# A streaming encoder step on 8 cores: late w_ada quarters used two groups later, and unread products in TensorE's waits

### What is the reference?

```python
mod = (jax.nn.silu(c) @ w_ada[l] + b_ada[l])[:, None, :]      # 1024 x 6144
sh_m, sc_m, g_m, sh_f, sc_f, g_f = jnp.split(mod, 6, axis=-1)
h = rmsnorm(x, norm_mix_w[l]) * (1.0 + sc_m) + sh_m
mix, ... = parallel_mixer(h, ...)                             # z, xbc, dt, q, k, v = split(h @ w_in)
x = x + g_m * mix
h = rmsnorm(x, norm_ffn_w[l]) * (1.0 + sc_f) + sh_f
f, ffn_new = conv_ffn(h, ...)                                 # h @ w_up, conv, silu(gate) * val, @ w_down
x = x + g_f * f
```

### What was edited?

The first 20 late quarters are used up to two groups later, with their loads placed behind units to match. `fill(n)` issues n fp32 products of the identity with 384 constant columns into bank 5; nothing reads them, and the next use of the bank starts afresh. Ten fills stand in the first stage and four around the last two sums of squares ahead of the FFN.

```diff
-        LATE_BEHIND = [5] * 5 + [6] * 2 + [7] * 3 + [8] * 9 + [9] + [10] + [11] * 3 + [14] * 3 + [15] + [17] * 4
-        LATE_AFTER = [8, 9, 10, 11, 11, 12, 13, 13, 14, 15, 15, 16, 17, 18, 19, 20,
-                      20, 21, 22, 22, 25, 26, 27, 28, 30, 31, 32, 32, 33, 35, 35, 36]
+        LATE_BEHIND = [5] * 3 + [6] * 2 + [7] * 2 + [8] * 12 + [9] + [10] + [11] * 3 + [14] * 3 + [15] + [17] * 4
+        LATE_AFTER = [10, 11, 11, 12, 13, 13, 14, 15, 15, 16, 17, 17, 18, 19, 20, 20,
+                      21, 21, 22, 22, 25, 26, 27, 28, 30, 31, 32, 32, 33, 35, 35, 36]
...
+            def fill(n):
+
+                for i in range(n):
+                    pe.matmul(PS[:, 5, 128:512], C("ident"), CONST[:, 0:384], start=True, stop=True)
+
             first_ada(0)
+            fill(3)
             ada_sum(0)
+            fill(6)
             first_ada(1)
+            fill(1)
             first_units(0)
             ada_sum(1)
...
             sum_sq(KT - 2, "x2_sq", 4, "x2_sums")
+            fill(1)
             sum_sq(KT - 1, "x2_sq", 4, "x2_sums")
+            fill(3)
```

### What does the profiler show before the change?

How to read it: one execution, slowest core, us unless ns; L and a number is a source line. 1 busy time by engine, 2 the same in 40 slices (tenths; PEclk the granted TensorE clock), 3 DMA queues, 4 the chain that set the end, 5 groups by cost and what they waited for, 6 DMA issues and landing times.

```text
span 527.8 us, 9086 instructions; the slowest of 8 cores (520.3 to 527.8 us)
## 1 busy us (share of the span) xinstructions
PE 471.3 (89%) x3257; PEld 409.3 (78%) x3257; DVE 214.1 (41%) x458; ACT 163.1 (31%) x442; POOL 59.0 (11%) x41
## 2 busy tenths in 40 slices
PE   0658989499999899999999999889799999999993
PEld 0326778398888888898888756579799999999992
DVE  1356549605551111232120374733546565551111
ACT  2464463204222221302303133442143434340001
POOL 0040023200200111132333301000000000000000
PEclk9977999699999999999999997999999999999998
DMA  8999101535647354470425212928987878784001
GB/s 231 332 310 339 48 2 41 158 121 168 233 127 237 116 200 119 160 240 1 149 91 170 103 39 62 320 89 261 358 297 250 260 252 274 245 256 151 1 1 47
DMA packets 25420, 90.50 MB, mean 171 GB/s; under 512 B 3228, under 2 KB 6256, under 8 KB 24096
## 3 DMA queue, kind: packets, MB, share of 16 engines
q1 hardware_dynamic: 24896, 88.67, 51.2%
q0 software_dynamic: 480, 1.24, 0.6%
HBM read 88.05 MB, written 1.85 MB: 170 GB/s over the span
## 4 chain that ended last, share of the span: by engine, by line
PE 77%; DVE 7%; DMA 6%; ACT 5%; issue 3%; SPq 1%; DVEq 0%; ACTq 0%
PE PS L517 32%; PE PS L511 6%; PE PS L512 6%; PE PS L513 6%; DMA x_T<-x_t 3%; PE PS L787 3%; PE PS L539 3%; PE PS L788 3%; PE PS L789 3%; DVE conv_acc L1112 2%; PE PS L824 2%; PE PS L505 2%; DMA weights_raw<-weights 2%; PE PS L843 1%; DMA w_ada_late<-w_ada 1%
## 5 line engine op out<-in xcount | busy, mean ns | idle before, releaser
L517 PE MATMUL PS<-ffn_in,tail_weights 128*128 128x150 f32 x704 | 92.1, 293 | 2.4 <-DVE ffn_in L1340 2.4
L517 PEld LDWEIGHTS PS<-ffn_in,tail_weights 128*128 128x128 f32 x704 | 91.5, 192 | 2.9 <-issue 2.9
L511 PE MATMUL PS<-h_hi,weights_hi 128*128 128x348 f32 x240 | 81.8, 341 | 4.0 <-DVE h_lo L1068 4.0
L512 PE MATMUL PS<-h_lo,weights_hi 128*128 128x348 f32 x240 | 78.6, 327 | 0.0
L513 PE MATMUL PS<-h_hi,weights_lo 128*128 128x348 f32 x240 | 78.4, 327 | 0.0
L1643 POOL TENSOR_TENSOR weights_lo<-weights_raw,weights_hi 128x1024 fp32r<-128x1024 f32 x18 | 45.5, 2529 | 193.8 <-ACT weights_hi L1397 193.8
L511 PEld LDWEIGHTS PS<-h_hi,weights_hi 128*128 128x128 f32 x240 | 46.4, 193 | 17.0 <-issue 17.0
L512 PEld LDWEIGHTS PS<-h_lo,weights_hi 128*128 128x128 f32 x240 | 46.6, 194 | 0.0
L513 PEld LDWEIGHTS PS<-h_hi,weights_lo 128*128 128x128 f32 x240 | 46.3, 193 | 0.0
L517 PE MATMUL PS<-g_T,tail_weights 128*128 128x148 f32 x352 | 45.4, 289 | 0.0
L517 PEld LDWEIGHTS PS<-g_T,tail_weights 128*128 128x128 f32 x352 | 44.7, 190 | 0.0
(11 more groups left out here) (269 smaller groups left out, 622.4 us busy)
## 6 DMA issues: line engine op xcount, KB each, us to landing
tail_weights<-weights SPq DMA_DIRECT2D x74, 512.0 KB, 5.0
w_ada_late<-w_ada SPq DMA_DIRECT2D x32, 512.0 KB, 4.9
weights_raw<-weights SPq DMA_DIRECT2D x28, 512.0 KB, 6.2
w_ada<-w_ada SPq DMA_DIRECT2D x4, 2048.0 KB, 26.0
x_T<-x_t SPq DMA_DIRECT2D x4, 1044.0 KB, 12.9
k_cache_T<-k_cache_t SPq DMA_DIRECT2D x1, 1024.0 KB, 6.1
v_cache_rows<-v_cache SPq DMA_DIRECT2D x1, 1024.0 KB, 9.6
x_own_T<-x_t SPq DMA_DIRECT2D x1, 600.0 KB, 13.3
```

What stands on the lines that cost most here:

```text
L511: pe.matmul(out, wh[:, ws], hi, start=start, stop=False)
L512: pe.matmul(out, wh[:, ws], lo, start=False, stop=False)
L517: return pe.matmul(out, raw_slot(n)[:, i * P:(i + 1) * P], v, start=start, stop=stop)
```

### How fast was the old version?

| | |
|---|---|
| time, median of 3 runs | 529.24 us (528.79 to 530.05) |
| profiled execution | 529.35 us, span of its slowest core 527.8 us |
| PE busy / DVE / ACT / POOL | 471.3 / 214.1 / 163.1 / 59.0 us |
| chain that ended last | PE 77%, DVE 7%, DMA 6%, ACT 5%, issue 3% |
| fp32 product of 348 columns, L524 | 554 ns mean of its records |
| late quarter, issue to landing | 3.6 / 4.9 / 8.1 us (least, median, most) |
| granted clock of the 8 cores | 0.963 to 0.976 |

### What was predicted before the run?

TensorE was taken to bound the kernel where the change acts (77% of the chain of waits). Terms 10.5 - 0.8 + 2.4 + 0.6 = 12.7 us gave 516.5 us; 0.8 us taken back made 517.3 us, range 514.5 to 521.5.

### Faster or slower?

Change in run time: -1.2%.

The changed kernel took 522.55 us (521.54 to 525.93), beside 530.05 us for the kernel before in the same comparison: ratio 0.9877, 95% interval 0.9843 to 0.9911, so 6.5 us faster (4.7 to 8.3). The forecast was 517.3 us, with a range of 514.5 to 521.5. Every ratio here leaves out disturbed runs, of which the median of 530.05 us counts two (553.4 and 555.03 us); without them the kernel before has a median of 529.24 us. The profiled execution took 522.29 us; its slowest core is core 4, with a span of 520.7 us. Lines of the file stand 8 to 10 further down than before.

The account below looks back on a forecast made before the run.

Parts of the forecast that it names:

- The wait for the first quarter and its clock: First late quarter: TensorE's 7.5 us wait and 3.0 us of half clock behind it would go, 10.5 us gained.
- The loss of 0.8 us as small waits: Quarters 17 and 19: one group, about 4.9 us of work, against a 4.9 us landing; 0.8 us comes back.
- The second allowance: Whole kernel: 0.8 us taken back for work of other engines that becomes last to arrive once TensorE runs ahead.
- The first stage, 2.4 us: Ahead of 32 us and at the first units: fills hold the clock, 2.4 us gained and carried down the serial chain.
- The 0.8 us at the small sums: First stage: with three fills in the gap, the small sums take 0.9 us instead of 1.84.
- The FFN, 0.6 us: FFN start: the 2.4 us wait stays, filled; the first unit at half clock ends 0.6 us sooner.

### Why was the prediction wrong: the loads behind the moved quarters?

The change made the kernel 6.5 us faster (ratio 0.9877, interval 0.9843 to 0.9911); 11.9 us had been forecast. The direction was right; the size fell outside the range, and one term explains most of it.

**The main cause of the outcome** is the later use of the late w_ada quarters (512 KB loads, used one or two groups of products later), and what the loads behind them took back. The move alone, without fills, took 0.9888 of the time before (5.9 us less). It removed a wait of 5.3 to 7.5 us for the first quarter and the half clock behind it. Some 60 us later, loads that TensorE and ScalarE need arrived late: the wait for the B rows, which ScalarE copies for TensorE's first product on the SSD state, rose from 1.3 to 3.3 us in the mean of the cores, 1.4 us for a later quarter were new, and on six of the eight cores the clock fell to 1.2 GHz behind them. With four quarters cut to a quarter of their bytes and nothing else changed, both waits (but for 0.4 us on one core) and the clock loss vanished, and the kernel took 0.9760 of the time before, 6.2 us less than the changed kernel.

**The wait for the first quarter and its clock, forecast at 10.5 us: right for the core it was read from.** From the copy of h_own, which frees the buffers of the quarters, until TensorE was ready for the B rows, that core took 83.1 us; with the light loads all cores took 72.2 to 72.3 us. That is 10.9 us. In the mean of the cores it is 9.1 us (81.3 to 72.2): 6.2 us of wait and 2.9 us of clock.

**The loss of 0.8 us as small waits: the step that failed.** The prediction set one group of work, 4.9 us, against the median landing of one quarter, 4.9 us. That median hides the bursts: in the kernel before, the six loads issued from 161.3 to 166.7 us took 4.9 to 8.1 us. With its full loads the changed kernel needed 1.7 us more than with the light ones up to the B rows (73.9 and 72.2 us), 2.0 us more than the kernel before for the wait there (3.3 and 1.3 us), and 1.8 us more behind it, at half clock (67.6 and 65.8 us). So 5.5 us were lost, not 0.8, and 3.6 of the 9.1 us were left: from the copy of h_own to the last late quarter the cores took 148.4 us before and 144.8 us after. From 148.7 us on seven loads of 512 KB were issued in 6.4 us; the last, the twelfth weight unit (unit 11), landed 11.21 us after its issue, where it had taken 8.07 us. Who needed unit 11 was not TensorE but ScalarE, which splits it and only then copies the B rows, and TensorE waited 3.9 us for those. The second allowance, 0.8 us for other engines that come last once TensorE runs ahead, pointed at the right kind of loss without looking for it. The row was there to read: in the kernel before, TensorE already waited for the B rows, 1.8 us on the core that was read and 0.4 to 1.8 us on all eight, so that path had no slack at all. The Trainium skill's page "DMA: Bandwidth & Descriptors" (Queues, rings and completion order) says that each DMA engine consumes descriptors in ring order; unit 11, behind the six others and late in landing, agrees.

**What the order of the queue does.** With weight units 9 to 11 put ahead of the quarters the wait for the B rows went to zero on every core and the wait for quarters rose from 1.4 to 3.4 us; the time was 0.9817 of before. From the copy of h_own to the last late quarter that kernel took 143.1 us, the changed one 144.8, and the one with light loads 138.0. The volume decides that somebody waits, the order who, and waiting at the quarters is somewhat cheaper here. With one quarter used a group earlier the wait for the B rows stayed at 3.6 us, so it is not that one load.

**The first stage, 2.4 us: too high.** The mean over the cores is 1.1 us (66.2 to 65.1 us from the last sum of x squares to the copy of h_own); over all kernels traced it is 66.3 us in the two without fills and 65.4 us in the six with them. The 0.8 us at the small sums, the eight 128x2 products ahead of the scale of h, were real for TensorE (1.84 to 1.02 us) and worth nothing. The next operation of VectorE, scale_mix with 4 elements per partition, took 1.82 us where it had taken 1.01, and ended at the same moment, 35.3 us, 0.02 us behind the first of two weight splits of GpSimd (3.1 us from 32.1 us). The Trainium skill's page "SBUF — State Buffer" (Terms) says that VectorE and GpSimd arbitrate for a port pair held for a full instruction, the loser blocked. The trace agrees, on all eight cores of all eight kernels traced, but no run here took the split away. Nor did the fills always hold the clock: on six of eight cores the first units ran at full clock, on two (0.52 in that stretch) they did not, and with the fills alone only three did. The prediction also let the first units start at 42.1 us; its row has 42.38 us.

**The FFN, 0.6 us: there, and larger.** The granted clock from 370 to 384 us rose from 0.76 to 0.88 on the eight cores to 1.00. From the last sum of squares to the last product of TensorE all six kernels with fills took 141.8 us on every core; the kernel before took 142.2 to 144.2 us, 143.1 in the mean, and the move alone 142.9. So the four fills there gave 1.3 us in the mean, and 0.4 us on the core that was read. The profiled execution does not end sooner for it, because its last store of y landed in 5.5 us in the mean, where it had landed in 3.8. With the fills alone that store took 6.0 us, with the move alone 4.2 us. No run here shows why, nor whether it is so in the other executions.

**Did the fills matter?** Alone they took 0.9957 of the time before (interval 0.9934 to 0.9979), 2.3 us less. Their profiled execution shows 0.2 us in the first stage and 1.3 us in the FFN, with the slower store against them. How far the clock adds to the loss behind the late loads is open in the timing: four fills in the wait for the B rows kept the clock at 1.00 on all cores and the stretch from the copy of h_own to the last late quarter 1.7 us shorter in its profiled execution, but the time was 0.9856, within the interval of the changed kernel.

### What carries over to other kernels?

When a wait for a load is closed by using it later, everything behind it moves forward, and the same bytes must arrive in less time. Follow the queue of loads from there to the next stretch in which it is busy, and time a load by what stands ahead of it, not by its median. A small wait of the old kernel on another chain (here 1.8 us) can mark the place where the gain will stop; and a load's user may be an engine whose next instruction is what TensorE needs.

### What did the runs show of the hardware?

- The same 512 KB load took 4.7 us at the median for quarters and 11.21 us as the last of seven issued in 6.4 us; the DMA engines were then 92% busy with 261 GB/s (150 to 160 us).
- A VectorE operation of 4 elements per partition (scale_mix) took 0.16 us three times in each execution and 1.00 to 1.83 us the first time, beside a GpSimd subtraction of 3.1 us. On all eight cores of all eight kernels traced it ended 0.02 us behind that subtraction, whenever it had started.
- Cores of one program differ in the clock they are granted. In the kernel before, one core of eight ran its first units at full clock without any fill; with the fills six did, and with the fills alone three. The wait ahead of those units does not tell them apart: after 2.66 us core 0 of the changed kernel ran at 0.52 and core 2 of the kernel with the fills alone at 1.00.
- The last store, 296 KB, took 3.6 to 4.0 us from issue to landing on the eight cores of the kernel before, and 3.6 to 6.9 us on those of the changed kernel.
